# First attention of a two-block transformer kernel: which engine copies the turned rows and which combines the differential rows

## The chip, the core and the metric

The kernel runs on 1 core of one Trainium2 chip. The metric is device microseconds of one execution. The kernel before took 1964.83 us, the median of 3 runs (1962.15 to 1966.79).

## The reference, cut to what matters

512 tokens of width 1024 pass through three layers. The change lies in the attention of the first one, which has two halves. The differential half has 4 heads with two rows of scores for each query: the output is the first softmax less lambda times the second, times the values. The sparse half ("nsa") has 8 heads in 2 key groups of 4, with a compressed branch, and two branches (selected and window) that at 512 tokens are plain causal attention; each branch is weighted by a gate.

```
p = softmax(mask(q @ k.T * scale))        # both rows of a differential head
a = p[0] - lam * p[1]
o_diff = a @ v
o_nsa = g0 * o_cmp + g1 * softmax(mask(q @ ks.T)) @ vs + g2 * softmax(mask(q @ kw.T)) @ vw
```

## The kernel before, in words

Nearly all of the time is weight matrices streamed through TensorE: SyncE loads a unit of weights, POOL splits it into a high and a low part, TensorE multiplies. Between the projections of the first layer and its output projection stands the first attention, about 169 to 289 us of the trace. TensorE has no other work there, and POOL has stopped splitting weights after a few units ahead and weighs rows of the attention instead.

The attention is a list of 48 steps, `STEPS` (L135 to L137): 16 differential steps (4 heads), then 32 sparse ones (4 pairs of heads by 2 branches). Within each of these 12 groups the query blocks come from the last to the first, so that the steps of a group have 512, 384, 256 and 128 keys; the text names a step by its keys. A step handles two rows m = 0, 1 (the two rows of a differential head, or two sparse heads), and passes through these stations:

- score (TensorE, L711): two matmuls into a pair of PSUM banks.
- maximum (VectorE, L1532, one for each row): adds the mask, keeps the row maximum, writes into `e_ring` in SBUF.
- exponent (ScalarE, L1111, two), with the row sum.
- reciprocal and coefficient (VectorE, L1539 and L1542 or L1550).
- weighing: a differential step becomes one row, first + coefficient x second: on VectorE in one instruction (L1547), or on POOL in two (L456 multiplies, L459 adds). `combined_by_dve` says which. A sparse step has both rows multiplied by POOL (L462).
- turn (TensorE transposes, L725): 128 x 128 blocks of the weighed row or rows into PSUM banks 4 and 5. A differential step uses one of the two in turn; a sparse step uses both.
- copy into `t_ring` in SBUF (ScalarE by the helper at L1024; VectorE at L1560, L1562, L1564).
- mix (TensorE, L739 or L752): times the values.

The order is software pipelined and written out by hand, the same loop over t on each engine. In round t TensorE scores step t, turns step t - 3 and mixes step t - 4 (`PAIR_TURN`, `PAIR_MIX`). The turn of a sparse step waits until the step before it is copied, and each mix waits for the copy of its own step (`copied`, L695). VectorE in round t takes the maxima of step t, the coefficient of t - 1 with the differential combination if it is its own, and its copy of t - 3. ScalarE copies t - 3 first and then takes the two exponents of t. Other work of VectorE and ScalarE is laid between: the head outputs (L1570, L1519, the helper at L1024), the norm of the differential output (L1222, L1770, L1225) and, in rounds 33, 35, 37 and 39, its multiplication (L1782).

Who copies now: of differential steps ScalarE copies 512 and 384, VectorE 256 and 128 (L1560). Of sparse steps ScalarE copies the first and VectorE the second row of 512 and 384 (L1564), and VectorE both rows of 256 and 128 (L1562). Who combines: VectorE for differential steps of 512 and 384, POOL for 256 and 128.

Of the kernel before, what the change touches and what calls it, by code (L numbers as in the profile page):

```python
# [22 lines left out]
P = 128  # L23
# [3 lines left out]
NB = S // P  # L27
# [109 lines left out]
STEPS = DIFF_STEPS + NSA_STEPS  # L137
NSA_FROM = len(DIFF_STEPS)
PAIR_TURN, PAIR_MIX = 3, 4
BOTH_BY_DVE = (0, 1)  # L140


def step_col(t):
    return 2 * (NB * (t // NB) + STEPS[t][3])


def combined_by_dve(t):
    return STEPS[t][0] == "diff" and STEPS[t][3] >= 2


def copies_by_act(upto):
    return sum(step[3] not in BOTH_BY_DVE for step in STEPS[:upto])


def copies_by_dve(upto):
    return sum(step[0] == "nsa" or step[3] in BOTH_BY_DVE for step in STEPS[:upto])


def fox_rows():
# [16 lines left out]
def two_blocks(nc, xt, cols_in, tabs_in, angles_in, w8, w11, out):  # L176
    ctx = ExitStack()
    with ctx:
        def sb(name, shape, dt=F32, where=None):
            return (where or ctx).enter_context(nc.sbuf_tensor(name, shape, dt))  # L180

        def sem(name):
            return ctx.enter_context(nc.semaphore(name))
# [58 lines left out]
        t_ring = sb("t_ring", [P, 2, 2, S], F32, region)  # L242
# [35 lines left out]
        psum = ctx.enter_context(nc.psum_tensor("psum", [P, 8, 512], F32))  # L278
# [18 lines left out]
        pair_maxed, coef_ready, pair_copied_dve, head_done = (  # L297
            sem(s) for s in ("pair_maxed", "coef_ready", "pair_copied_dve", "head_done"))
        later_set = sem("later_set")
        pair_exped, pair_copied_act, second_weighed, weighed, combined = (  # L300
            sem(s) for s in ("pair_exped", "pair_copied_act", "second_weighed", "weighed", "combined"))
# [197 lines left out]
        def _(pe):  # L499
# [193 lines left out]
                last_unit(hidden_of(1), DOWN_UNIT, banks, False)  # L693

            def copied(upto):  # L695
                pe.wait_ge(pair_copied_act, copies_by_act(upto))
                pe.wait_ge(pair_copied_dve, copies_by_dve(upto))

            def pair_attention(warm, extra):
# [320 lines left out]
        def _(act):  # L1020
            n = Count()

            def copy(out_ap, in_ap, **kw):
                return nc.scalar.activation(out_ap, in_ap, ACT.Copy, **kw)  # L1024
# [72 lines left out]
            def pair_attention(extra):  # L1097

                for t in range(len(STEPS) + PAIR_MIX + 2):
                    r = t - PAIR_TURN  # L1100
                    if 0 <= r < len(STEPS) and STEPS[r][3] not in BOTH_BY_DVE:
                        w = (STEPS[r][3] + 1) * P
                        act.wait_ge(pair_transposed, r + 1)
                        if r >= 2:
                            act.wait_ge(pair_mixed, r - 1)
                        copy(t_ring[:, r % 2, 0, 0:w], psum[:, 4 + (r % 2 if STEPS[r][0] == "diff" else 0), 0:w]).then_inc(pair_copied_act, 1)
                    if t < len(STEPS):
                        c, w = step_col(t), (STEPS[t][3] + 1) * P
                        for m in range(2):
                            act.wait_ge(pair_maxed, 2 * t + m + 1)  # L1110
                            nc.scalar.activation(e_ring[:, m, t % 4, 0:w], e_ring[:, m, t % 4, 0:w], ACT.Exp, scale=-1.0,  # L1111
                                                 bias=neg_max[:, c + m:c + m + 1], accum_out=row_sum[:, c + m:c + m + 1])\
                                .then_inc(pair_exped, 1)
                    r = t - PAIR_MIX - 1
                    if NSA_FROM <= r < len(STEPS) and STEPS[r][2:] == (2, 0):
                        head = STEPS[r][1]
                        act.wait_ge(pair_mixed, r + 1)
                        copy(h_hi[:, 4 + head, :], psum[:, 6 + head % 2, :]).then_inc(h_high, 1)
                    extra(t)
# [222 lines left out]
        def _(dve):  # L1342
            n = Count()
            v = nc.vector
# [168 lines left out]
            def low_of_bank(c, bank, scale=None):  # L1513
                dve.wait_ge(h_high, n.take("h_high"))
                hi = h_hi[:, c, :].bitcast(F32)
                if scale is not None:
                    ins = v.scalar_tensor_tensor(h_lo[:, c, :], psum[:, bank, :], scale, hi, ALU.mult, ALU.subtract)
                else:
                    ins = v.tensor_tensor(h_lo[:, c, :], psum[:, bank, :], hi, ALU.subtract)  # L1519
                ins.then_inc(h_low, 1)  # L1520
                n.take("h_low")

            def pair_attention(extra):

                for t in range(len(STEPS) + PAIR_MIX + 2):
                    if t < len(STEPS):
                        c, w = step_col(t), (STEPS[t][3] + 1) * P
                        if t >= 4:
                            dve.wait_ge(pair_transposed, t - 3)
                        dve.wait_ge(pair_scored, t + 1)  # L1530
                        for m in range(2):
                            v.tensor_tensor_reduce(e_ring[:, m, t % 4, 0:w], psum[:, 2 * (t % 2) + m, 0:w], later[:, S - w:S], 1.0, -NEG,  # L1532
                                                   ALU.add, ALU.min, accum_out=neg_max[:, c + m:c + m + 1]).then_inc(pair_maxed, 1)
                    r = t - 1
                    if 0 <= r < len(STEPS):
                        kind, head, b, i = STEPS[r]
                        c = step_col(r)
                        dve.wait_ge(pair_exped, 2 * (r + 1))
                        v.reciprocal(inv_sum[:, c:c + 2], row_sum[:, c:c + 2]).then_inc(coef_step, 1)  # L1539
                        dve.wait_ge(coef_step, n.take("coef_step"))  # L1540
                        if kind == "diff":
                            v.scalar_tensor_tensor(coef[:, c:c + 1], row_sum[:, c:c + 1], inv_sum[:, c + 1:c + 2], lam[:, 5:6],  # L1542
                                                   ALU.mult, ALU.mult).then_inc(coef_ready, 1)
                            if combined_by_dve(r):
                                w = (i + 1) * P
                                dve.wait_ge(coef_ready, r + 1)
                                v.scalar_tensor_tensor(e_ring[:, 0, r % 4, 0:w], e_ring[:, 1, r % 4, 0:w], coef[:, c:c + 1],  # L1547
                                                       e_ring[:, 0, r % 4, 0:w], ALU.mult, ALU.add).then_inc(combined, 1)
                        else:
                            v.tensor_tensor(coef[:, c:c + 2], gates[:, i, 3 * head + b:3 * head + b + 13:12], inv_sum[:, c:c + 2],  # L1550
                                            ALU.mult).then_inc(coef_ready, 1)
                    r = t - PAIR_TURN
                    if 0 <= r < len(STEPS) and (STEPS[r][0] == "nsa" or STEPS[r][3] in BOTH_BY_DVE):
                        kind, i = STEPS[r][0], STEPS[r][3]
                        w = (i + 1) * P
                        dve.wait_ge(pair_transposed, r + 1)
                        if r >= 2:
                            dve.wait_ge(pair_mixed, r - 1)
                        if kind == "diff":
                            v.tensor_copy(t_ring[:, r % 2, 0, 0:w], psum[:, 4 + r % 2, 0:w]).then_inc(pair_copied_dve, 1)  # L1560
                        elif i in BOTH_BY_DVE:
                            v.tensor_copy(t_ring[:, r % 2, :, 0:w], psum[:, 4:6, 0:w]).then_inc(pair_copied_dve, 1)  # L1562
                        else:
                            v.tensor_copy(t_ring[:, r % 2, 1, 0:w], psum[:, 5, 0:w]).then_inc(pair_copied_dve, 1)  # L1564
                    r = t - PAIR_MIX - 1
                    if 0 <= r < len(STEPS) and STEPS[r][0] == "diff" and STEPS[r][3] == 0:
                        head = STEPS[r][1]
                        inv = inv_sum[:, 8 * head:8 * head + 8:2]
                        dve.wait_ge(pair_mixed, r + 1)
                        v.tensor_tensor(o_diff[:, :, head * P:(head + 1) * P], psum[:, 6 + head % 2, :].rearrange("p (b e) -> p b e", b=NB),  # L1570
                                        inv.unsqueeze(2).to_broadcast([P, NB, P]), ALU.mult).then_inc(head_done, 1)
                    if NSA_FROM <= r < len(STEPS) and STEPS[r][2:] == (2, 0):
                        low_of_bank(4 + STEPS[r][1], 6 + STEPS[r][1] % 2)
                    extra(t)
# [218 lines left out]
            for j, name in enumerate(B_ORDER):  # L1793
# [28 lines left out]
                elif which == "gb":  # L1822
# [4 lines left out]
                    w = [col("w_short", 3 * c + k) for k in range(3)]  # L1827
# [312 lines left out]
```

## Time and profile before

| | |
|---|---|
| median of the runs | 1964.83 us |
| the profiled execution, by itself | 1961.61 us, of which the span is 1959.8 us |
| TensorE matmul busy over the span | 97% |
| VectorE, ScalarE, POOL busy over the span | 43%, 22%, 62% |
| first attention, 169 to 291 us: TensorE, VectorE, ScalarE, POOL busy | 108.5, 97.7, 78.8, 54.3 us of 122 |
| mean granted clock of TensorE | 0.989 |

An execution lasts 1.8 us longer than its span. Busy time of matmuls overlaps at their ends, so idle time of TensorE is read from what it waited for, not from busy time. The clock stands in shares of the full 2.4 GHz.

### The profile page before, as it was taken

What the parts mean: (1) busy time and instruction counts of PE and PEld (TensorE: products, weight loads), DVE (VectorE), ACT (ScalarE), POOL (GpSimd) and SP (SyncE); (2) the same over time, 40 slices, a digit from 0 to 9 for tenths busy, and PEclk for the clock granted to TensorE, in tenths of its full rate; (3) what the DMA queues carried; (4) which work ended last, traced back from release to release, by engine and by line L of the source; (5) the groups of instructions that cost most, each with busy time, mean ns of one, the idle gap of its engine ahead of it and who ended that gap; (6) DMA issues with size and microseconds to landing.
All of it is one profiled execution on the core that took longest, in us unless ns stands there. A gap on an engine that the chain in (4) does not pass through costs nothing.

```text
span 1959.8 us, 26040 instructions
## 1 busy us (share of the span) xinstructions
PE 1908.8 (97%) x9506; PEld 1546.7 (79%) x9506; DVE 845.2 (43%) x1452; ACT 428.0 (22%) x872; POOL 1209.0 (62%) x721
## 2 busy tenths in 40 slices
PE   9999989999999998999999999999999999999997
PEld 7876558888888897877888888889878788888886
DVE  6345873633431145345263334104893463433203
ACT  4344751311110020015131111002234331111000
POOL 7973445866666656650586666655767486666662
PEclk9999999999999998999999999999999999999998
DMA  5431002233333213330222333321323223233311
GB/s 202 135 117 39 2 1 76 86 96 89 93 119 101 80 44 97 91 92 1 75 76 96 96 91 111 103 84 52 108 75 108 68 84 95 87 96 114 106 59 43
DMA packets 44975, 166.20 MB, mean 85 GB/s; under 512 B 5216, under 2 KB 7520, under 8 KB 44896
## 3 DMA queue, kind: packets, MB, share of 16 engines
q1 hardware_dynamic: 44064, 162.99, 27.1%
q10 hardware_dynamic: 832, 2.11, 0.3%
q8 instruction: 55, 0.90, 0.2%
q14 instruction: 24, 0.20, 0.0%
HBM read 162.97 MB, written 2.10 MB: 84 GB/s over the span
## 4 chain that ended last, share of the span: by engine, by line
PE 83%; DVE 6%; issue 1%; POOL 1%; ACT 1%; POOLq 0%; DVEq 0%; ACTq 0%
PE psum L504 25%; PE psum L506 25%; PE psum L505 25%; DVE h_lo L1375 1%; PE psum L711 1%; DVE tmp L1417 1%; PE psum L725 1%; PE psum L787 1%; PE psum L549 1%; PE psum L805 1%; DVE e_ring L1532 1%; POOL w_lo L426 1%; PE psum L536 1%; POOL x L437 1%; PE psum L752 0%
## 5 line engine op out<-in xcount | busy, mean ns | idle before, releaser
L426 POOL TENSOR_TENSOR w_lo<-raw,w_hi 128x1024 fp32r<-128x1024 f32 (+1 forms) x287 | 752.1, 2620 | 23.9
L504 PE MATMUL psum<-h_hi,w_hi 128*128 128x512 f32 (+1 forms) x1848 | 703.6, 381 | 17.8 <-DVE tmp L1821 6.1
L505 PE MATMUL psum<-h_lo,w_hi 128*128 128x512 f32 (+1 forms) x1848 | 698.3, 378 | 0.0
L506 PE MATMUL psum<-h_hi,w_lo 128*128 128x512 f32 (+1 forms) x1848 | 698.2, 378 | 0.0
L423 POOL TENSOR_SCALAR w_hi<-raw 128x1024 fp32r<-128x1024 f32 (+1 forms) x287 | 323.5, 1127 | 579.1 <-PE psum L506 550.8
L504 PEld LDWEIGHTS psum<-h_hi,w_hi 128*128 128x128 f32 x1848 | 348.6, 189 | 92.1 <-issue 9.9
L506 PEld LDWEIGHTS psum<-h_hi,w_lo 128*128 128x128 f32 x1848 | 348.1, 188 | 71.3
L505 PEld LDWEIGHTS psum<-h_lo,w_hi 128*128 128x128 f32 x1848 | 348.3, 188 | 69.9 <-issue 0.2
L504 PE MATMUL psum<-g_hi,w_hi 128*128 128x512 f32 (+1 forms) x594 | 220.3, 371 | 0.0
L506 PE MATMUL psum<-g_hi,w_lo 128*128 128x512 f32 (+1 forms) x594 | 219.8, 370 | 0.0
L505 PE MATMUL psum<-g_lo,w_hi 128*128 128x512 f32 (+1 forms) x594 | 219.8, 370 | 0.0
L1498 DVE TENSOR_TENSOR tmp<-psum,scale_row 128x512 f32<-128x512 f32 x66 | 45.6, 690 | 286.9 <-PE psum L506 286.9
L1503 DVE TENSOR_TENSOR g_lo<-squares,g_hi 128x512 f32 (+1 forms) x66 | 126.3, 1914 | 59.9 <-ACT g_hi L1024 59.9
L1492 DVE COPY m_ffn<-psum 128x512 f32<-128x512 f32 x21 | 14.5, 691 | 273.5 <-PE psum L506 273.5
L505 PEld LDWEIGHTS psum<-g_lo,w_hi 128*128 128x128 f32 x594 | 112.1, 189 | 21.1
L504 PEld LDWEIGHTS psum<-g_hi,w_hi 128*128 128x128 f32 x594 | 111.8, 188 | 21.1
L506 PEld LDWEIGHTS psum<-g_hi,w_lo 128*128 128x128 f32 x594 | 111.6, 188 | 20.9
L1024 ACT ACTIVATE g_hi<-squares 128x512 f32 (+1 forms) x66 | 41.8, 633 | 371.9 <-DVE squares L1501 371.9
L437 POOL TENSOR_TENSOR x<-x,tmp 128x256 f32<-128x256 f32 x85 | 72.2, 871 | 65.8 <-DVE tmp L1417 65.7
L1085 ACT ACTIVATE squares<-tmp 128x512 f32<-128x512 f32 x66 | 41.8, 633 | 237.7 <-DVE tmp L1497 237.7
L1501 DVE TENSOR_TENSOR squares<-squares,tmp 128x512 f32<-128x512 f32 x66 | 73.1, 1107 | 2.7
L1497 DVE TENSOR_TENSOR tmp<-psum,scale_row 128x512 f32<-128x512 f32 x66 | 45.5, 690 | 56.7 <-PE psum L506 56.6
(266 smaller groups left out, 1763.8 us busy)
## 6 DMA issues: line engine op xcount, KB each, us to landing
raw<-in_wide SPq DMA_DIRECT2D x239, 512.0 KB, 3.6
raw<-in_down SPq DMA_DIRECT2D x48, 704.0 KB, 4.0
x<-in_xt ACTq DMA_DIRECT2D x4, 512.0 KB, 6.9
out<-x SPq DMA_DIRECT2D x16, 128.0 KB, 1.7
o_diff<-in_angles SPq DMA_DIRECT2D x1, 512.0 KB, 6.5
cols<-in_cols SPq DMA_DIRECT2D x1, 221.0 KB, 4.2
tabs<-in_tables SPq DMA_DIRECT2D x1, 208.0 KB, 5.7
k_fox<-forget ACTq DMA_DIRECT2D x8, 2.0 KB, 1.7
```

The lines of the kernel that those rows point to most:

```text
L423: nc.gpsimd.tensor_scalar(w_hi[:, slot, 0:w], raw[:, j % RAW, 0:w], 1.0, 1.0, ALU.mult, ALU.mult)\
L426: nc.gpsimd.tensor_tensor(w_lo[:, slot, 0:w], raw[:, j % RAW, 0:w], w_hi[:, slot, 0:w].bitcast(F32), ALU.subtract).then_inc(units_split, 1)
L437: nc.gpsimd.tensor_tensor(part, part, tmp_half(k), ALU.add).then_inc(x_ready, 1)
L504: pe.matmul(out_ap, lhs[0], rhs[0], start=first, stop=False)
L505: pe.matmul(out_ap, lhs[0], rhs[1], start=False, stop=False)
L506: return pe.matmul(out_ap, lhs[1], rhs[0], start=False, stop=last)
L1024: return nc.scalar.activation(out_ap, in_ap, ACT.Copy, **kw)
L1085: nc.scalar.activation(squares[:, 0, :], tmp[:, 0, :], ACT.Silu).then_inc(silu_ready, 1)
L1497: v.tensor_tensor(tmp[:, 0, :], group(), scale_row[:], ALU.mult).then_inc(evacuated, 1)
L1498: v.tensor_tensor(tmp[:, 1, :], group(), scale_row[:], ALU.mult).then_inc(evacuated, 1)
L1501: v.tensor_tensor(squares[:, 1, :], squares[:, 0, :], tmp[:, 1, :], ALU.mult).then_inc(hidden, 1)
L1503: v.tensor_tensor(g_lo[:, f, :], squares[:, 1, :], g_hi[:, f, :].bitcast(F32), ALU.subtract)\
```

## The change

Differential steps are all copied by ScalarE. Sparse steps of 256 and 128 keys have both rows copied by ScalarE in one instruction; those of 512 and 384 stay divided between ScalarE and VectorE. Differential steps of 384 keys are combined by POOL (L456 and L459), so that VectorE combines those of 512 keys alone. No DMA, matmul or transfer is added or moved.

```diff
-BOTH_BY_DVE = (0, 1)
+COPIED_BY_ACT = (0, 1)
 def combined_by_dve(t):
-    return STEPS[t][0] == "diff" and STEPS[t][3] >= 2
-def copies_by_act(upto):
-    return sum(step[3] not in BOTH_BY_DVE for step in STEPS[:upto])
+    return STEPS[t][0] == "diff" and STEPS[t][3] == NB - 1
 def copies_by_dve(upto):
-    return sum(step[0] == "nsa" or step[3] in BOTH_BY_DVE for step in STEPS[:upto])
+    return sum(step[0] == "nsa" and step[3] not in COPIED_BY_ACT for step in STEPS[:upto])
             def copied(upto):
-                pe.wait_ge(pair_copied_act, copies_by_act(upto))
+                pe.wait_ge(pair_copied_act, upto)
...
                     # ScalarE
-                    if 0 <= r < len(STEPS) and STEPS[r][3] not in BOTH_BY_DVE:
+                    if 0 <= r < len(STEPS):
                         w = (STEPS[r][3] + 1) * P
                         act.wait_ge(pair_transposed, r + 1)
                         if r >= 2:
                             act.wait_ge(pair_mixed, r - 1)
-                        copy(t_ring[:, r % 2, 0, 0:w], psum[:, 4 + (r % 2 if STEPS[r][0] == "diff" else 0), 0:w]).then_inc(pair_copied_act, 1)
+                        if STEPS[r][0] == "nsa" and STEPS[r][3] in COPIED_BY_ACT:
+                            copy(t_ring[:, r % 2, :, 0:w], psum[:, 4:6, 0:w]).then_inc(pair_copied_act, 1)
+                        else:
+                            copy(t_ring[:, r % 2, 0, 0:w], psum[:, 4 + (r % 2 if STEPS[r][0] == "diff" else 0), 0:w]).then_inc(pair_copied_act, 1)
...
                     # VectorE
-                    if 0 <= r < len(STEPS) and (STEPS[r][0] == "nsa" or STEPS[r][3] in BOTH_BY_DVE):
-                        kind, i = STEPS[r][0], STEPS[r][3]
-                        w = (i + 1) * P
+                    if 0 <= r < len(STEPS) and STEPS[r][0] == "nsa" and STEPS[r][3] not in COPIED_BY_ACT:
+                        w = (STEPS[r][3] + 1) * P
                         dve.wait_ge(pair_transposed, r + 1)
                         if r >= 2:
                             dve.wait_ge(pair_mixed, r - 1)
-                        if kind == "diff":
-                            v.tensor_copy(t_ring[:, r % 2, 0, 0:w], psum[:, 4 + r % 2, 0:w]).then_inc(pair_copied_dve, 1)
-                        elif i in BOTH_BY_DVE:
-                            v.tensor_copy(t_ring[:, r % 2, :, 0:w], psum[:, 4:6, 0:w]).then_inc(pair_copied_dve, 1)
-                        else:
-                            v.tensor_copy(t_ring[:, r % 2, 1, 0:w], psum[:, 5, 0:w]).then_inc(pair_copied_dve, 1)
+                        v.tensor_copy(t_ring[:, r % 2, 1, 0:w], psum[:, 5, 0:w]).then_inc(pair_copied_dve, 1)
```

## Rows read from the trace of the kernel before

**Rows 1.** Busy time by stretch: the attention, and the lower clock in it.

```profile
169.00:291.00 122.00, 108.46 (x830) 66.64 (x828) 97.65 (x355) 78.78 (x235) 54.33 (x50) 0.99 0.03 10
...
262.50:266.50 4.00, 4.00 (x19) 2.03 (x20) 3.01 (x8) 1.50 (x6) 1.04 (x2) 0.57 0.00 0
```

**Rows 2.** Waits of 169 to 291 us: us in total, times, longest us.

```profile
PE psum L725 <- DVE t_ring L1562: 7.3, 13, 1.8
...
PE psum L739 <- DVE t_ring L1560: 3.1, 6, 0.9
...
PE psum L725 <- DVE t_ring L1560: 0.7, 1, 0.7
```

**Rows 3.** Groups of instructions, 169 to 291 us, VectorE: busy us, mean ns | idle before.

```profile
L1562 DVE COPY t_ring<-psum 128x512 f32<-128x512 f32 x8 | 5.5, 691 | 1.3 <-PE psum L725 1.1 <-issue 0.3
...
L1562 DVE COPY t_ring<-psum 128x256 f32<-128x256 f32 x8 | 3.3, 417 | 0.6 <-PE psum L725 0.6
...
L1547 DVE SCALAR_TENSOR_TENSOR e_ring<-e_ring,coef 128x384 f32<-128x384 f32 x4 | 2.5, 620 | 0.1
L1560 DVE COPY t_ring<-psum 128x256 f32<-128x256 f32 x4 | 1.7, 419 | 0.0
```

**Rows 4.** The same view for ScalarE.

```profile
L1024 ACT ACTIVATE t_ring<-psum 128x512 f32<-128x512 f32 x12 | 7.2, 597 | 9.3 <-PE psum L725 9.2
...
L1024 ACT ACTIVATE t_cmp<-psum 128x256 f32<-128x256 f32 x1 | 0.4, 400 | 0.0
```

**Rows 5.** The same view for POOL.

```profile
L456 POOL TENSOR_SCALAR e_ring<-e_ring,coef 128x256 f32<-128x256 f32 x4 | 3.7, 924 | 19.2 <-DVE coef L1542 19.2
L459 POOL TENSOR_TENSOR e_ring<-e_ring 128x256 f32<-128x256 f32 x4 | 2.9, 728 | 0.3
L456 POOL TENSOR_SCALAR e_ring<-e_ring,coef 128x128 f32<-128x128 f32 x4 | 2.4, 602 | 3.2 <-DVE coef L1542 3.2
...
L459 POOL TENSOR_TENSOR e_ring<-e_ring 128x128 f32<-128x128 f32 x4 | 1.8, 456 | 0.3
```

**Rows 6.** Timeline of the differential heads: start us, us, engine, line.

```profile
176.87 0.22 DVE L1542 SCALAR_TENSOR_TENSOR coef<-row_sum,inv_sum,lam 128x1 f32<-128x1 f32 x1
...
195.41 0.55 PE L725 MATMUL psum<-tabs,e_ring 128*128 128x128 f32 x3
...
199.93 0.42 DVE L1560 COPY t_ring<-psum 128x256 f32<-128x256 f32 x1
200.26 0.42 DVE L1532 CUSTOM_DVE_ANT_0 e_ring<-psum,later 128x256 f32<-128x256 f32 x1
...
201.14 0.22 DVE L1542 SCALAR_TENSOR_TENSOR coef<-row_sum,inv_sum,lam 128x1 f32<-128x1 f32 x1
...
202.75 0.22 DVE L1542 SCALAR_TENSOR_TENSOR coef<-row_sum,inv_sum,lam 128x1 f32<-128x1 f32 x1
...
203.06 0.92 POOL L456 TENSOR_SCALAR e_ring<-e_ring,coef 128x256 f32<-128x256 f32 x1 [4.54 <-DVE coef L1542]
...
203.81 0.55 PE L725 MATMUL psum<-tabs,e_ring 128*128 128x128 f32 x3
```

**Rows 7.** Timeline of an ordinary sparse group.

```profile
226.20 0.16 DVE L1550 TENSOR_TENSOR coef<-gates,inv_sum 128x2 f32<-128x2 f32 x1
...
226.44 1.90 POOL L462 TENSOR_TENSOR e_ring<-e_ring,coef 128x1024 f32<-128x1024 f32 x1 [1.80 <-DVE coef L1550]
...
229.01 1.06 PE L725 MATMUL psum<-tabs,e_ring 128*128 128x128 f32 x8 [0.47 <-DVE t_ring L1562]
```

**Rows 8.** Timeline of a sparse group with a multiplication of the differential output.

```profile
245.70 0.16 DVE L1550 TENSOR_TENSOR coef<-gates,inv_sum 128x2 f32<-128x2 f32 x1
...
245.94 1.89 POOL L462 TENSOR_TENSOR e_ring<-e_ring,coef 128x1024 f32<-128x1024 f32 x1 [1.74 <-DVE coef L1550]
246.38 1.99 DVE L1782 TENSOR_TENSOR o_diff<-o_diff,diff_ms 128x512 f32<-128x512 f32 x1
...
249.82 1.06 PE L725 MATMUL psum<-tabs,e_ring 128*128 128x128 f32 x8 [1.79 <-DVE t_ring L1562]
```

## The prediction

> **What bounds the kernel now.** I read the page first: TensorE is busy 97% of the span, and the chain of waits runs mostly through it, so a change in the attention counts only where TensorE waits there. The table by stretch comes next: in the 122 us of the first attention TensorE is the busiest engine, but VectorE has 97.65 us, ScalarE 78.78, POOL 54.33 [rows 1]. Then the waits: TensorE's idle time in this stretch is nearly all put down to VectorE's copies of turned rows, and to exactly those the change moves: 7.3 us in 13 waits for the sparse short steps, 3.1 + 0.7 us for the differential ones [rows 2]. That is 11.1 us, the ceiling of the direct gain. The timelines then say what is late next if the copies are not, and that is where most of the ceiling goes. Here a group is the four steps of one head or branch, and "turn 512" the transposes of its 512-key step.
>
> **Copies of short sparse steps, VectorE to ScalarE.** VectorE loses 16 copies, 8 of 0.691 and 8 of 0.417 us, 8.8 us busy [rows 3]. ScalarE gains 16 in one instruction each, of 2 x 256 and 2 x 128 elements; its rows of the same element counts are 0.597 and 0.400 us [rows 4], so 8.0 us, on an engine with 43 us free in the stretch [rows 1]. The copy is not much shorter, but it starts at once: ScalarE takes it at the head of its round, VectorE after the maxima and the coefficient. Between turn 128 and turn 512 TensorE has a mix and a score to do, which cover the copy. Behind it on ScalarE stand the two exponents of the same round; their maxima become ready only about when the copy ends, and the coefficient that needs them is formed after the next step's maxima, so I cost the delay at nothing. Without that cover it is up to 0.6 us a short step. Once the cover is gone: in one group two table loads and a root follow in ScalarE's queue, and I charge one copy, +0.4 us.
>
> What is late next is POOL. Turn 512 also needs its rows weighed. In an ordinary group the coefficient starts at 226.20, POOL weighs from 226.44 for 1.90, to 228.34, and the turn starts at 229.01 after waiting for the copy [rows 7]. POOL's start hangs on the score and maxima before it, not on the copy that goes. So the turn can come at 228.34 + 0.10 (my allowance from an engine's end to TensorE's start; 0.0 and 0.2 are its ends) = 228.44: 0.57 us earlier. The same subtraction on the same rows of the other five ordinary groups gives 0.37, 0.37, 0.37, 0.40 and 0.40: together 2.5 us.
>
> Two groups have a multiplication of the differential output behind the coefficient or copy. There VectorE's multiplication at 246.38 took 1.99 us, ending 0.54 us after POOL's weighing (245.94 + 1.89 = 247.83), and the 1.79 us wait of turn 512 hangs on the maxima and copy queued behind it [rows 8]. With the copy gone the multiplication issues right after the coefficient, at 245.86, before POOL's 245.94. I let it run 0.55 us and POOL follow: 246.4 to 248.3, turn at 248.4 in place of 249.8, a gain of 1.4; 1.3 taken for each of the two groups, 2.6 us. If POOL still comes first, its weighing ends at 247.8 and the gain is not smaller, since nothing that turn 512 waits for then stands behind the multiplication.
>
> The Trainium skill says in "SBUF — State Buffer", section on the ports, that a VectorE instruction with two SBUF inputs contends with a POOL instruction that reads SBUF, and that whoever issues first holds the shared interface for the whole instruction. The trace agrees: 1.99 us, ending 0.54 us behind POOL [rows 8]. Read alone, the rule speaks against the change, which gives POOL more to read. By it VectorE's small coefficients are held behind POOL, as in the next paragraph; without it that paragraph's 0.7 us would go and the sum would be -6.1 in place of -5.4 us.
>
> A loss stands against these. VectorE still copies the second row of steps 512 and 384, now behind a coefficient that can start while POOL weighs; I charge 0.1 us for 7 groups, +0.7 us (an estimate; 0 and 0.4 a group are its ends, since the only hold shown, 1.4 us from 246.38 to 247.83 [rows 8], is of the longest weighing met at its start, and TensorE has a mix and a score to do meanwhile). Sparse part: -2.5 - 2.6 + 0.7 + 0.4 = -4.0 us.
>
> **The differential steps.** VectorE loses copies 256 and 128 and combination 384, of 0.62 us [rows 3]. POOL combines step 384 in two instructions. Its rows at 256 keys are 0.924 and 0.728, at 128 keys 0.602 and 0.456 [rows 5]; carried on by the same difference, 384 keys cost 1.25 + 1.00 us, and I allow 0.09 us between. Ends: not below the 256-key pair (1.65), not above three times the 128-key pair (3.17). POOL starts 0.31 after the coefficient (202.75 to 203.06 [rows 6]). So turn 384 comes 0.31 + 2.34 + 0.10 = 2.75 us after its coefficient starts.
>
> This closes a loop from head to head. Today turn 384 at 195.41 is followed by coefficient 384 of the next head at 201.14: 5.73 us of score, maxima, combination 512, copy 256 and maxima. Copy 256 takes 0.33 of it (199.93 to 200.26) and goes: 5.40. First coefficient 384 is at 176.87; the fourth turn is then at 176.87 + 4 x 2.75 + 3 x 5.40 = 204.07, where it stands at 203.81 today [rows 6]. So the differential part gains nothing: +0.3 us. The wait of TensorE moves from the copies (3.8 us [rows 2]) to turn 384, in one lump a head: 3.8 + 0.3 us over four turns is 1.0 us each at the least, and up to 1.5 us where the smaller stalls join it. With the ends of the POOL pair it is 4 x -0.6 = -2.4 or 4 x 0.9 = +3.6 us around this. POOL's queue takes it: its two other pairs of a head end before their turns, and its weights are split ahead.
>
> **The clock.** From 262.50 to 266.50 the granted clock was 0.57, with TensorE busy for the whole 4.00 us [rows 1]: 4.00 x 0.43 = 1.7 us lost. It came after the second of two waits of 1.8 us for VectorE's copies [rows 2, 8]. Both shrink to under 1 us, so I take the fall as gone: -1.7 us; the other end is 0.
>
> **Sum.** -4.0 + 0.3 - 1.7 = -5.4 us. The profiled execution took 1961.61 us with a span of 1959.8 us, 3.2 us under the median; I expect its like at 1956.2 and the median at 1964.83 - 5.4 = 1959.4 us. About 0.2% (3.9 us) is what a measurement can tell from no change.
>
> **Rivals.**
> - The clock fall stays: it need not hang on those two waits, since an equal wait before it (1.79 us up to 249.82 [rows 8]) was followed by none. Sum -3.7, 1961.1 us.
> - The full ceiling: POOL's pair is short and nothing takes the place of the copies. Against it stands POOL's end 0.67 us before the turn in rows 7, which leaves no room beyond that. -11.1 - 1.7 = -12.8, 1952.0 us.
> - POOL's pair is long, towards 3.2 us, or is held by VectorE's coefficients: 4 x 0.9 = +3.6 on the sum, -1.8, 1963.0 us. For it: POOL's 128-key multiplication costs 0.6 us, so little is known of the slope.
> - Slower: the lump of 1.0 to 1.5 us at turn 384 lets the granted clock fall in each differential head, as behind the sparse waits. Each fall costs 1.7 us, and by the same token the old one stays: -3.7 + 4 x 1.7 = +3.1, 1967.9 us. It decides from the third head that falls. Against it: the clock fell after only one of the two longer waits.
> - The change doesn't do what it says: the copies are moved, but TensorE waits the same for ScalarE, whose round begins with them. Turn and exponents would then queue; ScalarE's 43 us of room speak against it, and I give it no more than part of the third rival.
>
> **How the numbers follow.** Forecast 0.40, fall stays 0.18, ceiling 0.12, long pair 0.16, falls in the differential heads 0.14. Faster by over 0.2% (below 1960.9): 0.33 of the forecast, 0.05 of the second, all of the ceiling: 0.50. Slower by over 0.2%: half of the last, and 0.01 of the long pair: 0.08. Within: 0.42. The range runs from 1954.0, which holds the forecast with POOL's short pair and a part of the ceiling, to 1966.0, past the long pair; it leaves out most of the last case and the ceiling's end.
>
> **What would show it.** Right: TensorE's waits for L1560 and L1562 gone; in the differential heads a wait of 1.0 to 1.6 us of turn 384 for POOL's L459; POOL's L456 and L459 at 384 keys near 1.25 and 1.00; turn 512 of sparse groups starting about 0.1 us after L462 ends; L1782 nearer 1 us than 2 in rounds 33 and 37; the mixes of the differential part ending where they did; no clock fall near 260. Wrong: turn 384 not waiting, or the exponents of ScalarE late behind its copies, or another low stretch of the clock between 178 and 204.

## The result, and the profile after

The changed kernel takes 1957.41 us, the median of 8 runs (1955.14 to 1958.44). Against the 8 runs of the kernel before on the same chip (median 1964.32 us) the ratio is 0.9964, with a 95% interval of 0.9953 to 0.9975: some 7 us of 1964.83 are gone, and at least 4.9. The profiled execution took 1956.31 us with a span of 1954.5. Ratios go by fast executions alone: one of the twelve of POOL's combination alone, below, took 9818.1 us and is left out of its ratio, though not of its median (1964.47 us without it).

Between the two profiled executions all of it lies in the first attention. From its first score to the first transpose of its output, TensorE took 288.95 - 169.52 = 119.43 us before and takes 283.94 - 171.11 = 112.83 us now: 6.60 us less. The rows that this is read from, two of before and one of the changed kernel (its first score stands further down):

```profile
169.52 1.13 PE L711 MATMUL psum<-dqk 64*128 64x512 f32 x4
...
288.95 1.53 PE L766 MATMUL psum<-tabs,o_diff 128*128 128x128 f32 x12
```

```profile
283.94 1.53 PE L762 MATMUL psum<-tabs,o_diff 128*128 128x128 f32 x12
```

The stretch from there to the end of the span is 1670.85 before and 1670.56 after. The stretch ahead of the attention differs by 1.6 us the other way (169.52 against 171.11); over the nine profiles of this study the first score lies anywhere from 168.41 to 173.85, so experiments are best read by the length of the attention, and the medians beside it.

The table of waits of the changed kernel, for TensorE from 169 to 291 us (us in total, times, longest), answers to [rows 2]:

```profile
PE psum L721 <- POOL e_ring L455: 4.4, 4, 1.2
PE psum L721 <- POOL e_ring L458: 2.9, 6, 0.7
...
PE psum L721 <- DVE t_ring L1557: 0.8, 1, 0.8
```

The 11.1 us of waits for the moved copies are gone. In their place TensorE waits 8.1 us: 4.4 for POOL's addition in the four differential steps of 384 keys, 2.9 for POOL's weighing of the sparse ones, 0.8 for a copy of VectorE, for which 0.5 was waited before:

```profile
PE psum L725 <- DVE t_ring L1564: 0.5, 1, 0.5
```

By the table some 70% of what was cleared (8.1 of 11.6 us) was taken by what came next in line. The table does not hold all of the gain: its waits fell by 11.6 - 8.1 = 3.5 us, and the attention without the 1.7 us of the clock by 4.9. The difference stands in none of its rows.

The busy time of the same stretch, as in [rows 1] (the stretch, its length, busy us of TensorE, of its weight loads, of VectorE, ScalarE and POOL, the granted clock, the DMA share and GB/s), and POOL's new instructions by group, from 169 to 212 us:

```profile
169.00:291.00 122.00, 111.78 (x860) 70.85 (x859) 89.99 (x330) 89.38 (x262) 64.17 (x59) 1.00 0.04 10
```

```profile
L452 POOL TENSOR_SCALAR e_ring<-e_ring,coef 128x384 f32<-128x384 f32 x4 | 5.0, 1246 | 12.9 <-DVE coef L1541 12.9
...
L455 POOL TENSOR_TENSOR e_ring<-e_ring 128x384 f32<-128x384 f32 x4 | 4.0, 996 | 0.3
```

VectorE is 7.7 us less busy than before, ScalarE 10.6 and POOL 9.8 us more; as the attention now ends at 283.94, the window also holds more of what follows it.

The timeline of the differential heads answers to [rows 6]: coefficient 384 of the first head, its turn, and the fourth head's turn.

```profile
171.11 1.13 PE L707 MATMUL psum<-dqk 64*128 64x512 f32 x4
...
178.46 0.22 DVE L1541 SCALAR_TENSOR_TENSOR coef<-row_sum,inv_sum,lam 128x1 f32<-128x1 f32 x1
...
181.16 0.55 PE L721 MATMUL psum<-tabs,e_ring 128*128 128x128 f32 x3 [0.90 <-POOL e_ring L455]
...
205.47 0.55 PE L721 MATMUL psum<-tabs,e_ring 128*128 128x128 f32 x3 [1.15 <-POOL e_ring L455]
```

From the first score to the fourth turn 384 it is 34.36 us; before it was 203.81 - 169.52 = 34.29. The copies no longer stall anything there, and yet the four heads end where they ended. The sparse group with a multiplication of the differential output answers to [rows 8]:

```profile
246.02 0.16 DVE L1549 TENSOR_TENSOR coef<-gates,inv_sum 128x2 f32<-128x2 f32 x1
246.10 0.69 DVE L1775 TENSOR_TENSOR o_diff<-o_diff,diff_ms 128x512 f32<-128x512 f32 x1
...
246.26 4.97 POOL L458 TENSOR_TENSOR e_ring<-e_ring,coef 128x1024 f32<-128x1024 f32 x3 [1.41 <-DVE coef L1549]
...
248.59 1.09 PE L721 MATMUL psum<-tabs,e_ring 128*128 128x128 f32 x8 [0.37 <-POOL e_ring L458]
```

VectorE's multiplication now issues before POOL's weighing, takes 0.69 us in place of 1.99, and turn 512 waits 0.37 us in place of 1.79. The granted clock is 1.00 in every stretch of the sparse part.

### The profile page after: what moved, and what is told of

It reads as the page before. It is cut to its first block, busy times and chain, and to the rows that moved or that the text cites. A ratio compares the mean times of both kernels' runs of the same rounds, so it can differ in the third digit from the quotient of the medians.

```text
span 1954.5 us, 26044 instructions
## 1 busy us (share of the span) xinstructions
PE 1905.9 (98%) x9506; PEld 1543.4 (79%) x9506; DVE 834.5 (43%) x1424; ACT 435.9 (22%) x896; POOL 1220.0 (62%) x729
## 4 chain that ended last, share of the span: by engine, by line
PE 81%; DVE 6%; POOL 4%; issue 1%; ACT 1%; POOLq 0%; DVEq 0%
PE psum L500 24%; PE psum L502 24%; PE psum L501 24%; POOL w_lo L422 1%; DVE h_lo L1374 1%; DVE tmp L1416 1%; PE psum L783 1%; PE psum L545 1%; PE psum L801 1%; PE psum L721 1%; DVE e_ring L1531 1%; PE psum L707 1%; PE psum L532 1%; POOL w_hi L419 1%; POOL e_ring L458 1%
## 5 line engine op out<-in xcount | busy, mean ns | idle before, releaser
L1497 DVE TENSOR_TENSOR tmp<-psum,scale_row 128x512 f32<-128x512 f32 x66 | 45.5, 690 | 288.7 <-PE psum L502 288.7
L1027 ACT ACTIVATE psum<-m_ffn 128x512 f32<-128x512 f32 x18 | 10.9, 603 | 266.3 <-DVE m_ffn L1491 266.3
```

The source lines that it names most:

```text
L1497: v.tensor_tensor(tmp[:, 1, :], group(), scale_row[:], ALU.mult).then_inc(evacuated, 1)
```

## The experiments

The theory: the copies alone bring the gain; what POOL's combination costs in the differential heads eats what the copies gave there. The rival: what counts is the busy time taken off VectorE, by copies and combination alike. This table gathers what the seven runs showed; "attention" is the length from the first score to the first transpose of its output, "low clock" is 4 us x (1 - granted clock) summed over the 4 us stretches that show less than 1. Each ratio is to runs of the kernel before on the same chip; their median was 1964.14 us for the first four experiments and 1963.59 for the next two.

| kernel | attention, us | low clock in it, us | median, us | ratio to before, 95% interval |
|---|---|---|---|---|
| before | 119.43 | 1.7 | 1964.83 | |
| changed | 112.83 | 0 | 1957.41 | 0.9964 (0.9953 to 0.9975) |
| copies alone | 108.02 | 0 | 1952.77 | 0.9949 (0.9936 to 0.9962) |
| POOL's combination alone | 122.00 | 3.4 | 1964.58 | 1.0001 (0.9992 to 1.0010) |
| sparse copies alone | 112.69 | 0 | 1954.92 | 0.9953 (0.9940 to 0.9966) |
| differential copies alone | 114.78 | 1.7 | 1960.24 | 0.9979 (0.9970 to 0.9987) |
| POOL's pair longer | 115.20 | 0 | 1958.49 | 0.9968 (0.9956 to 0.9980) |
| all copies on ScalarE | 109.49 | 0 | 1953.85 | 0.9947 (0.9935 to 0.9960) |
| before, a second look | 120.70 | 3.4 | 1967.4 (one run) | |

**Copies alone.** The changed kernel, with VectorE combining 384 again:

```diff
-    return STEPS[t][0] == "diff" and STEPS[t][3] == NB - 1
+    return STEPS[t][0] == "diff" and STEPS[t][3] >= 2
```

> All copies as in the changed kernel, but VectorE combines the differential steps of 384 keys again, as before. Theory (the gain is the copies alone; in the differential heads POOL's combination of 384 takes the place of the copies and eats what they gave): turn 384 then waits for VectorE's one instruction, about 1.0 us after its coefficient starts in place of 2.7 us, and a head is bound by VectorE's own chain of some 6.9 us in place of 8.1. The fourth turn 384 comes some 4.6 us earlier than in the changed kernel, and the whole takes about 1952.8 us, 11.5 us under the kernel before. Rival (what counts is the busy time taken off VectorE, whatever the engine that gets it): 4 x 0.62 us come back to VectorE, and the kernel is 2.5 us slower than the changed one, 1959.9 us.

Measured 1952.77 us, and 108.02 us of attention, 4.81 less than the changed kernel. Its waits of TensorE in the attention, and turn 384 of two heads in succession with VectorE's combination ahead of the first:

```profile
PE psum L721 <- POOL e_ring L458: 2.6, 5, 0.9
...
PE psum L721 <- DVE t_ring L1557: 0.8, 1, 0.8
```

```profile
187.95 0.62 DVE L1546 SCALAR_TENSOR_TENSOR e_ring<-e_ring,coef 128x384 f32<-128x384 f32 x1
...
189.18 0.55 PE L721 MATMUL psum<-tabs,e_ring 128*128 128x128 f32 x3
...
196.06 0.55 PE L721 MATMUL psum<-tabs,e_ring 128*128 128x128 f32 x3
...
202.94 0.55 PE L721 MATMUL psum<-tabs,e_ring 128*128 128x128 f32 x3
```

The differential heads have no listed wait left; a head takes 196.06 - 189.18 = 6.88 us, against 8.10 in the changed kernel and 8.41 before. The fourth turn 384 stands 202.94 - 173.22 = 29.72 us after the first score, 4.64 earlier than in the changed kernel (4.6 was expected). That VectorE's chain sets the 6.88 us, as the expectation has it, is not shown: from 182.29 to 202.94 TensorE is busy for the whole 20.65 us and VectorE for 19.14. VectorE has more to do than in the changed kernel and the kernel is faster: the rival falls. This version beats the kernel before, and by its attention and its median the changed one too, though the ends of those two intervals overlap.

**POOL's combination alone.** The kernel before with that one part:

```diff
-    return STEPS[t][0] == "diff" and STEPS[t][3] >= 2
+    return STEPS[t][0] == "diff" and STEPS[t][3] == NB - 1
```

> The kernel before, with the one part that POOL combines the differential steps of 384 keys; all copies as before. Theory: turn 384 waits 2.75 us from its coefficient, and the copy of 256 keys stays in VectorE's chain, so a head takes 2.75 + 5.73 = 8.48 us in place of 8.41, and the first one is 1.0 us later: 1965.6 us, 1.3 us slower than before, which is within what can be told from no change. Rival: VectorE is 4 x 0.62 us less busy and the kernel 2.5 us faster, 1961.8 us.

Measured 1964.58 us, no difference; the rival's 2.5 us lie outside the interval. The fourth turn 384 stands 203.76 - 168.41 = 35.35 us after the first score, 1.06 us later than before (1.3 was expected). TensorE waits for both now, the copies and POOL:

```profile
PE psum L725 <- DVE t_ring L1562: 7.0, 13, 1.8
PE psum L739 <- DVE t_ring L1560: 2.6, 3, 0.9
PE psum L725 <- POOL e_ring L459: 2.0, 4, 0.9
```

```profile
203.76 0.55 PE L725 MATMUL psum<-tabs,e_ring 128*128 128x128 f32 x3 [0.37 <-POOL e_ring L459]
```

**Sparse copies alone.** Before, with both rows of the short sparse steps on ScalarE; the differential steps copied and combined as before (`COPIED_BY_ACT` is (0, 1), the steps of 128 and 256 keys):

```diff
+def dve_copies(step):
+    return step[3] in COPIED_BY_ACT if step[0] == "diff" else step[3] not in COPIED_BY_ACT
+def act_copies(step):
+    return step[0] == "nsa" or step[3] not in COPIED_BY_ACT
...
```

> The kernel before, with the one part that ScalarE copies both rows of the sparse steps of 256 and 128 keys. Theory: this part holds all of the gain measured, 5.0 us of waits and 1.6 us of lower clock: 6.6 us faster, 1957.7 us, like the changed kernel; the differential heads take 8.41 us each as before. Rival (busy time of VectorE): it has 8.8 of the 14 us taken off VectorE, so some 4.4 us faster, 1959.9 us.

The attention takes 112.69 us, 6.74 less than before, as the theory has it. The median lies lower than that explains, 1954.92 us, with an interval (6.7 to 11.8 us) whose near end the 6.7 us just reaches; the rest would have to come from outside the attention, where this study has nothing to show for it: between the two profiled executions the span differs by 1959.8 - 1953.1 = 6.7 us, as the attention does. TensorE's waits are those of before in the differential part and those of the changed kernel in the sparse part:

```profile
PE psum L747 <- DVE t_ring L1570: 3.1, 6, 0.9
PE psum L733 <- POOL e_ring L470: 1.7, 4, 0.7
```

**Differential copies alone.** The other half of the copies; the sparse short steps stay with VectorE:

```diff
+def dve_copies(step):
+    return step[0] == "nsa"
+def act_copies(step):
+    return step[0] == "diff" or step[3] not in COPIED_BY_ACT
...
```

> The kernel before, with the one part that ScalarE copies the differential steps of 256 and 128 keys; combination on VectorE and sparse copies as before. Theory: the differential heads fall from 8.41 to some 6.9 us, the fourth turn 384 comes 4.5 us earlier, nothing else changes and the lower clock of the sparse part stays: 1959.8 us. Rival (busy time): 2.8 us off VectorE, of which a part shows: about 1.5 us faster, 1962.8 us.

Measured 1960.24 us and 114.78 us of attention, 4.65 less than before. The waits for the sparse copies stay, and so does the lower clock (waits, then busy time by stretch):

```profile
PE psum L733 <- DVE t_ring L1570: 7.2, 14, 1.8
```

```profile
260.00:264.00 4.00, 4.00 (x20) 2.16 (x18) 3.12 (x6) 1.36 (x5) 1.71 (x2) 0.62 0.00 0
```

The two halves add: 6.74 + 4.65 = 11.39 us, and the copies together took 119.43 - 108.02 = 11.41 off the attention. The changed kernel has both halves and keeps only 6.60: POOL's combination costs 4.81 us beside them.

**POOL's pair longer.** The changed kernel, with one more instruction between POOL's two at 384 keys, by 1.0, so that what is computed stays:

```diff
                         pool.wait_ge(second_weighed, n.take("second_weighed"))
+                        if i == 2:
+                            nc.gpsimd.tensor_scalar(e_ring[:, 1, t % 4, 0:w], e_ring[:, 1, t % 4, 0:w], 1.0, 1.0, ALU.mult, ALU.mult)\
+                                .then_inc(second_weighed, 1)
+                            pool.wait_ge(second_weighed, n.take("second_weighed"))
```

> The changed kernel, with one more POOL instruction in each differential step of 384 keys, between its two: the second row multiplied by 1.0. Theory (POOL's pair stands on the path from head to head): each fourth turn 384 comes later by the duration of the added instruction, and the fourth by four times that. The instruction lasts between 0.5 us (by the rows of the weight split at 1024 elements) and 1.25 us (by POOL's multiplication at 384 keys), so the kernel is 2 to 5 us slower than the changed one, 1959.4 to 1962.4 us, and the profile shows the fourth turn later by 4 x the duration that it shows. Rival (POOL's pair is hidden behind other waits): the same as the changed kernel, 1957.4 us.

The added instruction, the waits of TensorE, and the busy time of the differential part:

```profile
L456 POOL TENSOR_SCALAR e_ring<-e_ring 128x384 f32<-128x384 f32 x4 | 2.0, 510 | 0.3
```

```profile
PE psum L725 <- POOL e_ring L459: 6.7, 4, 1.7
```

```profile
210.53 0.55 PE L725 MATMUL psum<-tabs,e_ring 128*128 128x128 f32 x3 [1.75 <-POOL e_ring L459]
```

```profile
173.80:212.00 38.20, 30.23 (x182) 18.10 (x181) 25.24 (x107) 26.85 (x84) 23.86 (x28) 1.00 0.07 26
```

The fourth turn 384 comes 210.53 - 173.79 = 36.74 us after the first score, 2.38 later than in the changed kernel, and the attention is 2.37 us longer: 4 x (0.51 + 0.09 between two instructions) = 2.4. POOL's pair is on the path from head to head, microsecond for microsecond. The median, 1958.49, is 1.1 us above the changed kernel's and under the 1959.4 expected; the two intervals overlap, so the median alone does not settle it.

**All copies on ScalarE.** The copies alone, taken further:

```diff
-COPIED_BY_ACT = (0, 1)
+COPIED_BY_ACT = (0, 1, 2, 3)
```

> The version with the copies alone, taken further: ScalarE copies both rows of the sparse steps of 512 and 384 keys too, so VectorE copies nothing. Theory: what is left of TensorE's waits there is 2.6 us for POOL's weighing and 0.8 us for VectorE's second row; at most the 0.8 goes, ScalarE gets some 8 us more work in 108 and has 23 us free, and its longer copies stand ahead of the exponents. So 1952.0 to 1953.5 us, no difference from 1952.8 that can be measured. Rival (every copy taken off VectorE pays, as the first ones did): 10 us of VectorE's busy time less, 2 to 4 us faster, 1949 to 1951 us.

Measured 1953.85 us, no difference that the intervals tell, as expected; but the attention grew by 1.47 us, to 109.49, which was not. The wait for VectorE's second row is gone, and the wait for POOL's weighing has grown from 2.6 us:

```profile
PE psum L721 <- POOL e_ring L458: 5.0, 7, 1.0
```

That fits ScalarE's longer copies standing ahead of the exponents, which POOL's coefficients need; this was not taken apart further.

**Before, a second look at its clock.**

> The kernel before, unchanged, for a second look at its clock. Theory (the lower clock in the sparse part comes after the waits of 1.8 us for VectorE's copies, not after every one): one or two stretches of the clock near 0.57 between 248 and 268 us of its span, and the attention lasts 119.4 us from its first score to the turn of its output, or about 1.5 us more for a second fall. Rival (the fall was an accident of one execution): no fall, and 118 us.

Its timeline shows the first of the two long waits, and the busy time by stretch the clock behind it:

```profile
254.17 1.94 PE L725 MATMUL psum<-tabs,e_ring 128*128 128x128 f32 x8 [1.79 <-DVE t_ring L1562]
```

```profile
252.00:256.00 4.00, 2.21 (x12) 1.75 (x12) 3.17 (x14) 1.09 (x4) 2.32 (x3) 0.74 0.00 0
256.00:260.00 4.00, 4.00 (x15) 1.94 (x14) 2.39 (x5) 1.36 (x5) 0.36 (x1) 0.50 0.00 0
```

The granted clock of 0.50 is the lower of its two levels, 1.2 GHz. The transposes behind the wait take 1.94 us where they take 1.06 at the full clock. There is one fall here, as in the first profile, but a longer one (3.4 us against 1.7), and the attention is 1.27 us longer; the expectation had allowed some 1.5 us for a second fall. In each of the four profiles that keep the sparse copies on VectorE, and so the two waits of 1.79 us, the clock falls after one or both of them (before: the second; this look: the first; differential copies alone: the second; POOL's combination alone: both). In none of the five others, whose longest wait is 1.75 us, does it fall in the attention. So the rival, an accident of one execution, is out. That these waits bring the fall is read from where it stands; no run varied their length alone. Which of the two waits it follows differs from one execution to the next.

## Why the prediction came out as it did, point by point

- **Bound, and ceiling of the direct gain**: shown. The waits of [rows 2] went, and with all that was taken off (copies alone) the table lists no wait in the differential heads any more; the attention then loses 11.4 us, 9.7 of it beside the clock.
- **The differential part gains nothing**: shown, by the same steps. POOL's pair was put at 1.25 + 1.00 us and took 1.246 and 0.996; from the coefficient to turn 384 it was 2.75 and is 181.16 - 178.46 = 2.70; a head 8.15 and is (205.47 - 181.16) / 3 = 8.10; the fourth turn +0.3 and is +0.07; the wait at turn 384, put at 1.0 to 1.5 us a head, is 0.90 once and 1.15 three times. Taking POOL's part out gives 4.81 us, lengthening it by 0.60 a head costs 2.37.
- **Sparse part, -4.0 us**: the mechanism held, the size was low. The attention lost 6.60 us; less the 1.7 of the clock, and with the 0.07 by which the differential part is longer, that is -5.0. Two terms missed, by about 0.5 us each. The two groups with a multiplication were put at 1.3 us each, 2.6 together; from one score 512 to the next they take 9.08 and 10.19 us, against 10.61 and 11.72: 1.53 each, 3.06 together. The rest was put at 2.5 us less two charges, 0.7 for VectorE's second rows held behind POOL and 0.4 for ScalarE's queue at the table loads, so 1.4; it gave 5.0 - 3.06 = 1.9. The charges came only in part: the coefficients are held, 462 ns in the mean against 306 before, but turns wait for a second row only once, for 0.81 us in the last group, where 0.5 us was waited before, and none waits for a copy of ScalarE. How much of the 0.5 us the charges make up, and how much the 2.5, the profiles do not tell apart. The 306 ns also say that the hold of 1.4 us was not the only one in the trace of before, as the prediction has it: a coefficient that meets no weighing takes 0.16 us.
- **The clock, -1.7 us**: the fall is gone, as forecast. One profile of the kernel before lost 1.7 us to it, the second look 3.4; in the five profiles without the waits of 1.79 us there is none. What in those waits brings the fall stays open.
- **The rivals**: that the fall stays, that the clock falls in the differential heads, and that POOL's pair is long are out. Waits of 0.90 and 1.15 us there, and of up to 1.75 us in the longer pair, left the clock at 1.00. The full ceiling is out, since 8.1 us of other waits came in; without POOL's combination the attention does lose 11.4 us.
- **The sum**: -5.4 us and a median of 1959.4, against some 7 us by the ratio, whose interval (4.9 to 9.2 us) holds the forecast, and a median of 1957.41. In the profiles the attention lost 6.60 us: 1.0 more than forecast in the sparse part and 0.2 in the differential one. That the profiled execution took 1956.31 us, where 1956.2 was expected, is luck: the stretch ahead of the attention, which the change does not touch, was 1.6 us longer in it and hid that miss.

## What to carry to other kernels

When a wait is taken off the path, work out what is late next before counting the gain, group by group: here the 11.1 us gave way to 8.1 us of other waits, 7.3 of them for POOL. Two moves bundled into one change can undo each other: the copies gave the differential heads 4.65 us, and moving a combination of 0.62 us to an engine that needs 2.25 for it took them back, because the loop from head to head runs through that step. Off-loading an engine that is busy is worth something only at the instructions that others wait for.

## What the runs showed of the hardware that was not expected

VectorE instructions with two SBUF inputs were held while POOL added or multiplied two tensors, and not while it multiplied one tensor by a column. In the changed kernel the coefficient at 240.00 waits for POOL's weighing (L458, three in a row from 237.56 on) and takes 1.03 us. With the copies alone the coefficient at 190.83 takes 0.35 us and ends with POOL's addition, at 190.43 + 0.73. But in the changed kernel the coefficient at 187.47, of two SBUF inputs as well, runs in the midst of L452 (186.88 to 188.12) in the 0.22 us that it takes with POOL idle; so do the other three like it. The Trainium skill's "SBUF — State Buffer", section "Who interferes with whom", has a VectorE instruction with two SBUF inputs contend with a POOL instruction that reads SBUF. The first two cases agree with it; the four under L452 do not, although L452 reads `e_ring` in SBUF, and here the measurement decides. First the rows of the changed kernel, then those of the copies alone:

```profile
186.88 1.24 POOL L452 TENSOR_SCALAR e_ring<-e_ring,coef 128x384 f32<-128x384 f32 x1 [2.94 <-DVE coef L1541]
...
187.47 0.22 DVE L1541 SCALAR_TENSOR_TENSOR coef<-row_sum,inv_sum,lam 128x1 f32<-128x1 f32 x1
...
237.56 4.59 POOL L458 TENSOR_TENSOR e_ring<-e_ring,coef 128x1024 f32<-128x1024 f32 x3 [2.89 <-DVE coef L1549]
...
240.00 1.03 DVE L1549 TENSOR_TENSOR coef<-gates,inv_sum 128x2 f32<-128x2 f32 x1
```

```profile
190.43 0.73 POOL L455 TENSOR_TENSOR e_ring<-e_ring 128x256 f32<-128x256 f32 x1
...
190.83 0.35 DVE L1541 SCALAR_TENSOR_TENSOR coef<-row_sum,inv_sum,lam 128x1 f32<-128x1 f32 x1
```

The other surprise is the clock. Of eight waits of 1.79 us, two in each of four profiles, five were followed by a fall to the lower level and three were not; waits of up to 1.75 us in the longer pair were followed by none. So the length of the wait alone does not tell when the clock falls, and nothing here shows whether what TensorE did around it decides.
